# Output projection of the sample frames with w_out as the stationary operand, and the sum of squares over partitions by a matrix of ones

## The diff under test

The sample tile's output is computed with channels on the partitions. For each of 8 blocks of 128 output channels, 8 products with a 128x128 block of w_out as the stationary operand and the 32 mixed frames as the moving operand add into 32 columns of one bank. The frames of x for the residual come as a transposed copy that the host prepares (xst), and the output is stored transposed and turned back on the host. The sum of squares then runs over 8 blocks in the free dimension (a reduction on VectorE) and over 128 partitions (one f32 product with a matrix of ones after tile 9, which leaves the sum in all partitions). GpSimd takes the power of 128x32 elements, and VectorE scales by it and by final_g as columns; the store is issued after that of tile 11. The new tensors lie in the space of XH, which is no longer used by then.

```diff
@@ tensor_program
     def output(p, hf):
         b = banks.take(pe, ('out', p, hf))
-        n = 32 if p == 'h' else 128
...
-            if p == 'h':
-                pe.wait_ge(s.at('mixph', 3) if e_ < 4 else s.at('mixch', e_ - 4))
-                lh = m.MIXPH[:, e_, :] if e_ < 4 else m.MIXCH[:, e_ - 4, :]
-            elif e_ < 4:
+            if e_ < 4:
...
+    def output_h():
+
+        b = banks.take(pe, ('outh',))
+        pe.wait_ge(s.at('wout'))
+        pe.wait_ge(s.at('mixph', 3))
+        pe.wait_ge(s.at('mixch', 3))
+        for blk in range(8):
+            for e_ in range(8):
+                rhs = m.MIXPH[:, e_, :] if e_ < 4 else m.MIXCH[:, e_ - 4, :]
+                i = pe.e.matmul(m.PS[b][:, blk * 32:(blk + 1) * 32], lhsT=m.WOUT[:, e_, blk * 128:(blk + 1) * 128],
+                                rhs=rhs, start=e_ == 0, stop=e_ == 7)
+        i.then_inc(*s.up('made', ('outh',)))
+
+    def sum_h():
+        b = banks.take(pe, ('ssh',))
+        pe.wait_ge(s.at('ones'))
+        pe.wait_ge(s.at('sqs'))
+        pe.e.matmul(m.PS[b][:, 0:32], lhsT=m.ONES[:], rhs=m.SQS[:], start=True, stop=True).then_inc(
+            *s.up('made', ('ssh',)))
...
         if p == 7:
-            output('h', 0)
-            output('h', 1)
+            output_h()
+        if p == 9:
+            sum_h()
@@ scalar_program
         if p == 7:
-            square_out('h', last)
-            last = 'h'
+            act.e.activation(out=m.SQT[:], in_=m.XST[:], func=AF.Square, scale=1.0 / 32.0)._wait_ge(
+                *s.at('resh')).then_inc(*s.up('sqt'))
@@ vector_program
+    def residual_h():
+        dve.wait_ge(s.at('xst'))
+        dve.e.tensor_tensor(out=m.XST[:], in0=r3(ps(('outh',))[:, 0:256], 8), in1=m.XST[:], op=ALU.add)._wait_ge(
+            *s.at('made', ('outh',))).then_inc(*s.up('resh', bank=('outh',)))
+
+    def sum_h():
+        dve.e.tensor_reduce(out=m.SQS[:], in_=m.SQT[:].rearrange("p b r -> p r b"), axis=mybir.AxisListType.X,
+                            op=ALU.add)._wait_ge(*s.at('sqt')).then_inc(*s.up('sqs'))
+
+    def mean_h():
+        dve.e.tensor_scalar(out=m.RSH[:], in0=ps(('ssh',))[:, 0:32], scalar1=EPS_RMS, scalar2=None,
+                            op0=ALU.add)._wait_ge(*s.at('made', ('ssh',))).then_inc(*s.up('eps_h', bank=('ssh',)))
+
+    def finish_h():
+        dve.e.tensor_tensor(out=m.XST[:], in0=m.XST[:], in1=m.RSH[:].unsqueeze(1).to_broadcast([128, 8, 32]),
+                            op=ALU.mult)._wait_ge(*s.at('rsh')).then_inc(*s.up('ynh'))
+        dve.e.tensor_tensor(out=m.XST[:], in0=m.XST[:], in1=m.PP[:, 153:161].unsqueeze(2).to_broadcast([128, 8, 32]),
+                            op=ALU.mult)._wait_ge(*s.at('ynh')).then_inc(*s.up('finh'))
...
         if p == 7:
-            residual('h', 0)
-            finish(last)
-            residual('h', 1)
-            last = 'h'
+            residual_h()
+            dve.e.memset(m.ONES[:], 1.0).then_inc(*s.up('ones'))
+        if p == 8:
+            sum_h()
+        if p == 9:
+            mean_h()
+        if p == 11:
+            finish_h()
@@ gpsimd_program
         if p == 7:
-            root_out('h')
+            pool.e.memset(m.NEGR[:], -0.5).then_inc(*s.up('negr'))
+        if p == 9:
+            pool.wait_ge(s.at('negr'))
+            power(m.RSH[:], m.RSH[:], m.NEGR[:], s.at('eps_h'), s.up('rsh'))
@@ sync_program
+    sp.wait_ge(s.at('hg', 'h'))
+    sp.e.dma_start(out=m.XST[:].rearrange("p b r -> p (b r)"), in_=m.xst_d).then_inc(*s.landed('xst'))
...
-        if p == 7:
+        if p == 11:
             store('h')
```

More of the change, by code:

```diff
@@ L22 @@
 EPS_LN = 1e-5
-NPP = 153
+NPP = 161
 NHG = 4
@@ L130, in place @@
     m.xh_d = din("xh", (64, 1024))
+    m.xst_d = din("xst", (128, 256))
     m.cpool_d = din("cpool", (128, 256))
@@ L143, in place @@
     m.yp_d = dout("yp", (NPH, 128, 1024))
-    m.ys_d = dout("ys", (32, 1024))
+    m.ys_d = dout("ys", (128, 256))
     m.st_d = dout("states", (128, 540))
@@ L259, in place @@
     m.VH, o = at(o, "VH", (128, 4, 16, 2), BF16)
+    m.XST, z = at(o, "XST", (128, 8, 32), F32)
+    m.SQT, z = at(z, "SQT", (128, 8, 32), F32)
+    m.SQS, z = at(z, "SQS", (128, 32), F32)
+    m.RSH, z = at(z, "RSH", (128, 32), F32)
+    m.NEGR, z = at(z, "NEGR", (128, 32), F32)
+    m.ONES, z = at(z, "ONES", (128, 128), F32)
     m.XH, o = at(o, "XH", (64, 1024), F32)
+    assert z <= o
     m.HTH, o = at(o, "HTH", (128, 8, 64), BF16)
@@ L287, in residual_of @@
 def residual_of(m, p):
-    return (m.XH[0:32, :], 32) if p == 'h' else (m.XR[p % NXR][:], 128)
+    return m.XR[p % NXR][:], 128
 def stat(m, p, kind, n=128):
@@ L449, in output @@
                 lh = m.MIXC[q % 2][:, e_ - 4, pq * 128:(pq + 1) * 128]
-            i = pe.e.matmul(m.PS[b][0:n, :], lhsT=lh, rhs=m.WOUT[:, e_, hf * 512:(hf + 1) * 512], start=e_ == 0,
+            i = pe.e.matmul(m.PS[b][:], lhsT=lh, rhs=m.WOUT[:, e_, hf * 512:(hf + 1) * 512], start=e_ == 0,
                             stop=e_ == 7)
         i.then_inc(*s.up('made', ('out', p, hf)))
+    def output_h():
[15 more added lines that the diff above has]
+            *s.up('made', ('ssh',)))
     gain()
@@ L934, in residual @@
         sl = slice(hf * 512, hf * 512 + 512)
-        if p != 'h':
-            dve.wait_ge(s.at('xr%d' % (p % NXR), p))
+        dve.wait_ge(s.at('xr%d' % (p % NXR), p))
         dve.e.tensor_tensor(out=y[:, sl], in0=ps(name)[0:n, :], in1=y[:, sl], op=ALU.add)._wait_ge(
@@ L1209, in store @@
     def store(p):
-        y, n = residual_of(m, p)
-        sp.wait_ge(s.at('fin', p))
         if p == 'h':
-            sp.e.dma_start(out=m.ys_d, in_=y).then_inc(*s.landed('ys'))
-        else:
+            sp.wait_ge(s.at('finh'))
+            sp.e.dma_start(out=m.ys_d, in_=m.XST[:].rearrange("p b r -> p (b r)")).then_inc(*s.landed('ys'))
+        else:
+            y, n = residual_of(m, p)
+            sp.wait_ge(s.at('fin', p))
             sp.e.dma_start(out=m.yp_d[p], in_=y).then_inc(*s.landed('yp%d' % (p % NXR), p))
@@ L1331, in _pack_pp @@
     pp[:, 149:153] = col4(inp['ln_b'][0])
+    pp[:, 153:161] = np.asarray(inp['final_g'], np.float32).reshape(8, 128).T
     pp[:, 21:145] = dw.T.reshape(4, 128, NTAP).transpose(1, 0, 2).reshape(128, 4 * NTAP)
@@ L1394 @@
             xh[32:64] = xpr[b, 2048 - 32:2048].reshape(2, 16, 1024).transpose(1, 0, 2).reshape(32, 1024)
+        xst = np.ascontiguousarray(xh[0:32].reshape(32, 8, 128).transpose(2, 1, 0).reshape(128, 256))
         m = dict(shared)
-        m.update(xp=xp, xh=xh,
+        m.update(xp=xp, xh=xh, xst=xst,
                  cpool=_channels(cpool[2 * c:2 * c + 2], 32, 1),
@@ L1411 @@
         y_prompt[b, s * 2048:(s + 1) * 2048] = np.asarray(r[c]['yp']).transpose(1, 0, 2).reshape(2048, 1024)
-        y_sample[2 * c:2 * c + 2] = np.asarray(r[c]['ys']).reshape(2, 16, 1024)
+        y_sample[2 * c:2 * c + 2] = np.asarray(r[c]['ys']).reshape(128, 8, 32).transpose(2, 1, 0).reshape(
+            2, 16, 1024)
         st = np.asarray(r[c]['states'])
```

## The program it belongs to

```python
# mix: pooling branch and convolution branch, concatenated (1024 channels)
y = x + jnp.einsum('bte,ed->btd', jnp.concatenate([pool_out, conv_out], axis=-1), w_out)
...
def rms_norm(x, g):
    x32 = x.astype(jnp.float32)
    y = x32 * lax.rsqrt(jnp.mean(x32 * x32, axis=-1, keepdims=True) + RMS_EPS)
    return (y * g.astype(jnp.float32)).astype(x.dtype)
...
y_prompt = rms_norm(yp, final_g)   # 4 x 4096 frames: 2048 per core
y_sample = rms_norm(ys, final_g)   # 16 x 16 frames: 32 per core
```

## The kernel as it stood

| quantity | value |
|---|---|
| median of three runs | 279.1 us |
| profiled execution | 278.24 us, span of its slowest core 277.1 us |
| TensorE products (PE) busy | 254.0 us, 92% of the span |
| VectorE (DVE) busy | 177.4 us, 64% |
| ScalarE (ACT) busy | 153.0 us, 55% |
| GpSimd (POOL) busy | 58.8 us, 21% |
| chain that ended last | 81% PE |

### Profiler output for the unedited kernel

The page is one execution under the profiler, slowest core; times in us unless marked ns, Lnnn a source line. Parts: engine busy times, 40 slices in busy tenths (PEclk is TensorE's granted clock), DMA queues, the critical chain, the costliest instruction groups (busy, mean ns, idle before and its releaser), DMA issues.

```text
span 277.1 us, 4887 instructions; the slowest of 8 cores (275.0 to 277.1 us)
## 1 busy us (share of the span) xinstructions
PE 254.0 (92%) x1768; PEld 138.5 (50%) x1768; DVE 177.4 (64%) x288; ACT 153.0 (55%) x271; POOL 58.8 (21%) x106
## 2 busy tenths in 40 slices
PE   3368998799999999999999799999999999999991
PEld 1167447656544554444666454545544544454440
DVE  1444154366499999998986564357573755657883
ACT  0554448878822478743399826825706542363374
POOL 0428622455400020005100002102201210121231
PEclk9999999999999999999999999999999999999997
DMA  6999999500699863538796019131425443445235
GB/s 136 315 306 335 348 302 323 169 2 0 108 135 179 222 105 108 77 116 162 143 155 128 2 44 328 32 128 76 154 76 227 160 160 140 165 159 211 94 151 227
DMA packets 23097, 44.39 MB, mean 160 GB/s; under 512 B 9665, under 2 KB 13377, under 8 KB 22946
## 3 DMA queue, kind: packets, MB, share of 16 engines
q1 hardware_dynamic: 21298, 38.90, 44.8%
q0 software_dynamic: 1488, 4.85, 11.2%
q10 hardware_dynamic: 288, 0.33, 0.3%
HBM read 38.00 MB, written 10.93 MB: 177 GB/s over the span
## 4 chain that ended last, share of the span: by engine, by line
PE 81%; DMA 4%; ACT 4%; issue 3%; DVE 2%; POOL 2%; SPq 1%; ACTq 0%
PE PS L337 43%; PE PS L450 21%; PE PS L431 5%; DMA XA<-xp 4%; PE PS L391 4%; PE PS L403 3%; ACT HG L567 2%; DVE HG L788 2%; PE PS L328 2%; PE PS L346 1%; PE PS L378 1%; POOL STAT L1081 1%; POOL STAT L1086 1%; ACT HT L576 1%; PE PS L361 1%
## 5 line engine op out<-in xcount | busy, mean ns | idle before, releaser
L337 PE MATMUL PS<-HT,WIN 128*128 128x512 bf16 x576 | 130.3, 379 | 1.2 <-ACT U L581 0.9
L337 PEld LDWEIGHTS PS<-HT,WIN 128*128 128x128 bf16 x576 | 55.4, 98 | 64.7 <-issue 1.5
L631 ACT ACTIVATE JUNKB<-XR 128x1024 bf16<-128x1024 f32 x12 | 12.7, 1057 | 41.8 <-DVE XR L937 41.8
L596 ACT ACTIVATE WT<-WTAB,PP 128x384 bf16<-128x384 f32 x64 | 33.8, 604 | 3.0 <-DMA WTAB<-wtab 3.0
L937 DVE TENSOR_TENSOR XR<-PS,XR 128x512 f32<-128x512 f32 x32 | 22.0, 688 | 19.7 <-PE PS L450 19.6
L450 PE MATMUL PS<-WOUT,PL 128*128 128x512 bf16 x128 | 32.9, 379 | 0.0
L450 PE MATMUL PS<-WOUT,MIXC 128*128 128x512 bf16 x128 | 32.8, 379 | 0.0
L788 DVE SCALAR_TENSOR_TENSOR HG<-XA,STAT,GB 128x1024 bf16<-128x1024 f32 x16 | 21.3, 1331 | 17.4 <-POOL STAT L1081 17.1
L576 ACT ACTIVATE HT<-PS 128x1024 bf16<-128x1024 bf16 x16 | 16.3, 1023 | 14.6 <-PE PS L328 14.6
L1081 POOL TENSOR_TENSOR STAT<-STAT,NEGH 128x1 f32<-128x1 f32 (+2 forms) x34 | 19.6, 577 | 2.8
L450 PEld LDWEIGHTS PS<-WOUT,MIXC 128*128 128x128 bf16 x128 | 12.5, 98 | 15.1
(11 more groups left out here) (116 smaller groups left out, 313.3 us busy)
## 6 DMA issues: line engine op xcount, KB each, us to landing
XA<-xp SPq DMA_DIRECT2D x16, 512.0 KB, 15.4
XR<-xp SPq DMA_DIRECT2D x16, 512.0 KB, 3.4
STG<-w_in SPq DMA_DIRECT2D x12, 512.0 KB, 16.5
yp<-XR SPq DMA_DIRECT2D x12, 512.0 KB, 2.8
vdram<-VST SPq DMA_DIRECT2D x4, 520.0 KB, 4.2
VS<-vdram SPq DMA_DIRECT2D x4, 520.0 KB, 6.1
WIN<-w_in POOLq DMA_DIRECT2D x2, 1024.0 KB, 16.7
WOUT<-w_out POOLq DMA_DIRECT2D x1, 2048.0 KB, 19.0
```

What stands on the lines that cost most here:

```text
L337: i = pe.e.matmul(m.PS[b][:], lhsT=weights(blk, k), rhs=m.HT[:, q, k, :], start=k == 0, stop=k == 7)
L596: act.e.activation(out=m.WT[ch % 4][:, :, j * 16:(j + 1) * 16], in_=m.WTAB[i][:], func=AF.Copy, scale=m.PP[:, 13 + j:14 + j]).then_inc(*s. ...
L631: act.e.activation(out=m.JUNKB[0:n, :], in_=y, func=AF.Square, scale=1.0 / 32.0, accum_out=stat(m, p, 2, n))._wait_ge(*s.at('res', (p, 1)) ...
```

## A guess before measuring

TensorE was taken to bound the late stage: 3.67 - 1.58 - 0.25, about 1.8 us less on the path, giving 277.3 us, 8 times in 10 between 276.2 and 278.7 us.

## On the chip

New time over old: 0.9904, so faster.

The median went from 278.89 us to 276.07 us over four runs each, a ratio of 0.9904 with a 95% interval of 0.9879 to 0.9930. The kernel is faster, by 2.0 to 2.8 us. Medians count every execution, while ratios and the means of cores given further down leave out the few in which one die ran at a lower granted clock; without these the medians of the second set are 276.16 us and 278.46 us.

What follows compares the result with a forecast made beforehand.

Steps and rivals of the forecast that it cites:

- TensorE bounds the kernel where the change acts.: From 234.6 to 271.3 us the chain is TensorE's products but for 0.01 us; time taken there moves the end one for one.
- The prices of the products: On TensorE: old sample tile 3.67 us, its 64 new products about 1.58 us, the added ones product 0.1 to 0.4 us.
- The rest lies beside the path.: Work off TensorE adds nothing to the path; VectorE loses two 0.68 us additions and a finish, gaining six short operations.
- The ones product's wait: Queued some 8.6 us after the sample tile, its sum needing perhaps 5 us, the ones product should not keep TensorE waiting.
- the way to slower: GpSimd's 5 us power holds up the next roots, VectorE and then the banks: 282.3 us fully exposed; slower given 0.05.
- The price of the power: On GpSimd, the power of 32 columns takes about 5 us, from 593 ns for one column and 1016 ns for four.

Runs made afterwards that it cites:

- the second set: Further runs of the changed kernel and the kernel before, beside the follow-up experiments: 276.4 us against 278.52 us, ratio 0.9930 (0.9915 to 0.9946).

## Afterwards

### Why the prediction was right, and where its reasons were not

The forecast was 277.3 us in a range of 276.2 to 278.7 us, about 1.8 us less than the 279.1 us before. The medians are 276.07 us, which lies 0.1 us below the range, and, in a second set, 276.4 us. Applied to the 279.1 us, the measured ratios (0.9904 and 0.9930) give 276.4 and 277.1 us, both in the range. The trace shows 2.1 us less.

**The main cause.** The sample tile's products take 1.60 us of TensorE instead of 3.67 us in a stage where TensorE sets the end, and at the same time the sample tile leaves the turn that runs through this stage once per tile: residual on VectorE, square and sum on ScalarE, root on GpSimd, scaling on VectorE, and only then the second half of the next tile's residual. The trace shows 34.59 us from the first sample product to the last product of all, against 36.67 us, so 2.08 us. Both halves are needed. With the new products alone, and the old row sum and scaling behind them, the kernel took 277.46 us against 278.52 us, 0.9 us faster by the ratio, with that piece at 35.64 us. With the old products put back and the rest of the change kept it took 278.34 us against 278.52 us, no gain (36.65 us). With both it took 276.4 us (34.60 us).

**"TensorE bounds the kernel where the change acts."** With the change as made this held: the chain that ended last stays on TensorE from the sample products to the last product, and twice the sample products (128 in 3.21 us) lengthened the piece from 34.60 us to 36.20 us, by just what they cost. Of the kernel before it was read too simply. The chain showed only 0.01 us between the products, but TensorE was already held up by 0.17 us there, and time taken from it alone did not move the end one for one: of 2.07 us, 1.03 us came through.

**The prices of the products.** The forecast took 64 products of 32 moving columns for 1.58 us, from a projection of the same form that runs 32 in 0.79 us; they took 1.60 us, 25.0 ns each. The Trainium skill, in "TensorE: Matmul & The Clock Gate", section "Wait — 56ns, not 53.3ns?", states that the start-to-start time of matmuls never drops below about 25 ns however few columns move; the trace agrees with 25.0 ns at 32 columns. The ones product was put at 0.25 us, inside 0.1 to 0.4 us, and took 0.14 us. With the 0.17 us that TensorE no longer waits at the last pointwise products, which the forecast did not have, this makes 2.1 us instead of 1.8 us: the size was off by 0.3 us, all of it in these two terms.

**"The rest lies beside the path."** This step was wrong. Before the change the roots of the sample tile and of tiles 8 and 9 began on GpSimd at 240.19, 244.22 and 248.28 us, and ScalarE's activations (LNOT) for the last pointwise products stood behind tile 9's square. GpSimd's records, ScalarE's, and the chain that ended last:

```profile
...
240.19 0.21 POOL L1093 TENSOR_SCALAR STAT<-STAT 32x1 f32<-32x1 f32 x1 [4.40 <-ACT JUNKB L631]
...
244.22 0.22 POOL L1093 TENSOR_SCALAR STAT<-STAT 128x1 f32<-128x1 f32 x1 [3.18 <-ACT JUNKB L631]
...
248.28 0.22 POOL L1093 TENSOR_SCALAR STAT<-STAT 128x1 f32<-128x1 f32 x1 [3.19 <-ACT JUNKB L631]
...
```

```profile
...
248.10 2.76 ACT L623 ACTIVATE LNOT<-PS,PP 128x512 bf16<-128x512 f32 x4
...
```

```profile
...
250.35 0.65 PE PS L431 x3
251.00 0.01 issue
251.01 2.97 PE PS L431 x13
...
```

One turn of a tile through the engines took about 4.05 us, more than TensorE's 3.45 us for a tile, in the stretch of the sample tile and tiles 8 and 9 where no other large products come between. The last of the four activations ended at 250.86 us and the fourth pointwise product began at 251.01 us: TensorE already waited 0.17 us for the end of that chain. Shortening TensorE's part by 2.07 us alone made the chain the bound: the next turns ran at 4.03 and 4.05 us, and 1 us came back as waits in the transposes and the last pointwise products. The forecast counted VectorE's busy time, found less of it, and so had nothing against the step; but the busy time was not the limit. With the new products, the scaling of the sample tile moved behind tile 11 and an operation of the same 1.27 us in its place, the sample's turn fell from 4.03 us to 2.74 us, the piece to 34.44 us, and the kernel took 276.62 us against 279.45 us. That the time came out near the forecast is in part luck: the change also happens to make exactly this move, and the forecast did not count it. Its new operations for the sample tile, 0.42 us for the residual and 0.59 us for the reduction, don't wait in VectorE's queue for a root, and its scaling stands behind tile 11.

**The ones product's wait, and the way to slower.** The forecast let the sum of squares take 5 us and the ones product come 8.6 us after the sample tile; the reduction was done 4.8 us after the sample's products and the ones product began 8.66 us after them, so TensorE did not wait for it. The price of the power was about right (5.43 us where 5 us were estimated), and it did hold up the next root by 1.7 us, but that root was ready at 253.8 us and VectorE came to it at 255.03 us, so it cost nothing.

**Trace and time.** The time is that of the slowest of eight cores, and they scatter by 2 us ahead of the sample tile. The mean span of the eight cores scatters less, and it follows the piece in the trace in every kernel that was run beside its own runs of the kernel before:

| kernel | piece, less than 36.67 us by | mean span of the cores, less than before by |
|---|---|---|
| the whole change | 2.07 us | 1.98 us |
| new products alone | 1.03 us | 0.89 us |
| old products put back, the rest kept | 0.02 us | -0.03 us |
| the whole change, sample products done twice | 0.47 us | 0.38 us |
| new products alone, the sample's scaling moved late | 2.23 us | 2.19 us |

**What stays open.** The first medians differ by 2.8 us, of four runs each; nothing was found that the change would speed up ahead of the sample tile, and the table speaks for scatter there.

### What to carry to other kernels

When a long operand is moved past a narrow stationary one, try turning the product round. Here 16 products moved 512 columns each, 8192 in all, and 64 products moved 32 each, 2048 in all. A product of 512 columns took 216 ns in a full tile (3.45 us for 16); one of 32 columns took 25.0 ns, where the same rate per column would give 13.5 ns. So a quarter of the columns did not cost a quarter of the time, but 64 short products still beat 16 long ones, 1.60 us to 3.67 us. Before counting such a gain, look for the chain through the other engines that turns once per tile, and measure the turn (here 4.05 us against 3.45 us of TensorE), not the busy time of its engines. An operation that waits for a far engine should not stand in the queue ahead of one that frees the next step.

### What the runs showed of the hardware

A stationary operand of 32 columns cost more than 16 products with a full one. TensorE's weight loads before the change, 233.5 to 239 us (start us, us, engine, line, operation, count, idle before):

```profile
...
234.51 0.54 PEld L450 LDWEIGHTS PS<-WOUT,MIXPH 128*32 128x32 bf16 x4 [0.42 <-issue]
...
238.07 0.55 PEld L450 LDWEIGHTS PS<-WOUT,PL 128*128 128x128 bf16 x4 [0.42 <-issue]
...
```

On entering and on leaving the 128*32 form the next load was not drawn ahead of the running products (0.42 us idle, against 0.12 us between two loads in the full tiles), and the sample tile took 3.67 us where 16 products of the full form take 3.45 us, so about 0.11 us for each change of form; putting the old products back brought them back at 3.56 us, with 7.01 us instead of 6.92 us for the 32 products behind. The Trainium skill, in "TensorEngine Tiling (Array Packing)", section "Key Properties", says that a change of the tiling mode drains TensorE; the trace agrees, if the 128*32 form counts as such a mode, and gives the price.

GpSimd's power goes by columns: 0.57 us for one, 1.02 us for four, 5.43 us for 32 on 128 partitions, so about 0.15 us for each further column; one column on 32 partitions took 0.56 us, as long as on 128. The ones product, a single f32 product of 32 columns, stands in the trace as two and took 0.14 us.
